# The last expert blocks of a mixture-of-experts layer: one block in each turn of the closing loop in place of two, with its halves in column halves of the PE array

**Profile.** How to read it: one execution, slowest core, us unless ns; L and a number is a source line. 1 busy time by engine, 2 the same in 40 slices (tenths; PEclk the granted TensorE clock), 3 DMA queues, 4 the chain that set the end, 5 groups by cost and what they waited for, 6 DMA issues and landing times.

```text
span 851.9 us, 11091 instructions
## 1 busy us (share of the span) xinstructions
PE 769.6 (90%) x4311; PEld 411.3 (48%) x4311; DVE 280.2 (33%) x614; ACT 148.3 (17%) x262; POOL 39.3 (5%) x60
## 2 busy tenths in 40 slices
PE   3899999988999998999999886989999998989874
PEld 2587486443554444955534342554555352533432
DVE  3121656853621539532222121222221221212016
ACT  1133232110312012301111010111121110111103
POOL 0000032323010000000000000000000000000000
PEclk9999999999999999999999998999999999989998
DMA  9975244656675288989899999999999999999981
GB/s 333 389 244 192 104 147 168 230 199 227 231 272 208 102 307 334 385 336 422 337 422 419 422 421 420 422 420 420 421 421 420 421 421 420 422 420 420 421 338 50
DMA packets 66132, 279.56 MB, mean 328 GB/s; under 512 B 6896, under 2 KB 8960, under 8 KB 41248
## 3 DMA queue, kind: packets, MB, share of 16 engines
q1 hardware_dynamic: 62592, 272.20, 80.2%
q0 software_dynamic: 1856, 4.79, 1.7%
q10 hardware_dynamic: 1632, 1.87, 0.7%
HBM read 277.23 MB, written 1.61 MB: 327 GB/s over the span
## 4 chain that ended last, share of the span: by engine, by line
PE 57%; DMA 25%; issue 7%; DVE 3%; SPq 2%; POOL 2%; ACT 2%; PEld 1%; PEldq 1%; DVEq 0%; ACTq 0%; POOLq 0%
PE bank L1908 18%; DMA up_homes<-in_w_exp_up 12%; DMA up_extra<-in_w_exp_up 9%; PE bank L1646 9%; PE bank L1939 5%; PE bank L1639 5%; PE bank L1891 3%; PE bank L1785 3%; PE bank L1959 3%; POOL lev_k L776 2%; PE bank L1607 2%; PE bank L1812 2%; DMA up_homes<-in_w_ada 1%; DMA up_homes<-in_w_sh_up 1%; PE bank L1591 1%
## 5 line engine op out<-in xcount | busy, mean ns | idle before, releaser
L1908 PE MATMUL bank<-up_homes,x_g 128*32 128x512 f32 (+2 forms) x1072 | 201.7, 620 | 24.8 <-DMA up_extra<-in_w_exp_up 13.8
L1908 PEld LDWEIGHTS bank<-up_homes,x_g 128*32 128x32 f32 (+2 forms) x1072 | 61.5, 122 | 123.4 <-issue 122.2
L1646 PE MATMUL bank<-up_homes,down_homes 128*128 128x512 f32 x256 | 112.5, 594 | 1.7 <-issue 1.7
L1939 PE MATMUL bank<-down_homes,hid_t 128*32 128x512 f32 (+2 forms) x584 | 91.0, 595 | 1.4 <-DMA down_homes<-in_w_exp_down 0.7
L1908 PE MATMUL bank<-up_extra,x_g 128*32 128x512 f32 (+1 forms) x288 | 85.2, 636 | 4.2 <-DMA up_homes<-in_w_exp_up 4.2
L1646 PEld LDWEIGHTS bank<-up_homes,down_homes 128*128 128x128 f32 x256 | 47.6, 190 | 61.5 <-issue 61.5
L1466 DVE TENSOR_TENSOR y_lo<-bank,y_hi 128x512 fp32r<-128x512 f32 x52 | 33.8, 686 | 104.0 <-ACT y_hi L989 104.0
L1456 DVE SCALAR_TENSOR_TENSOR hid<-silu_g,slot_gate,bank 128x256 f32<-128x256 f32 x26 | 12.5, 480 | 164.9 <-ACT silu_g L994 164.9
L1639 PE MATMUL bank<-down_homes,up_homes 128*128 128x256 f32 x224 | 49.3, 380 | 0.6 <-issue 0.6
L1959 PE MATMUL bank<-y_hi,put_back 128*128 128x512 f32 x108 | 44.6, 413 | 5.2 <-DVE y_lo L1466 3.4
L1939 PEld LDWEIGHTS bank<-down_homes,hid_t 128*32 128x32 f32 (+2 forms) x584 | 25.2, 115 | 47.6 <-issue 47.6
(11 more groups left out here) (278 smaller groups left out, 821.0 us busy)
## 6 DMA issues: line engine op xcount, KB each, us to landing
up_homes<-in_w_exp_gate SPq DMA_DIRECT2D x53, 1024.0 KB, 21.4
up_homes<-in_w_exp_up SPq DMA_DIRECT2D x53, 1024.0 KB, 23.8
down_homes<-in_w_exp_down SPq DMA_DIRECT2D x53, 1024.0 KB, 24.2
up_homes<-in_w_ada SPq DMA_DIRECT2D x12, 2048.0 KB, 9.4
up_homes<-in_w_in SPq DMA_DIRECT2D x12, 2048.0 KB, 9.3
up_extra<-in_w_exp_gate SPq DMA_DIRECT2D x11, 1024.0 KB, 22.0
up_extra<-in_w_exp_up SPq DMA_DIRECT2D x11, 1024.0 KB, 25.8
down_extra<-in_w_exp_down SPq DMA_DIRECT2D x11, 1024.0 KB, 24.2
```

The costliest lines, as they stand in the source:

```text
L1646: ins = mm(out[:, :], h_t[:, k, tok(h)], w[:, k, :], start=k == 0, stop=k == KD - 1)
L1908: yield mm(gu_bank[slots, :].rearrange("p (b n) -> p b n", b=2), x_g[:, k, st * QUAD + slots.start:st * QUAD + slots.stop], w[i][:, k], st ...
L1939: yield mm(y_bank[h][slots, :], hid_t[:, f, slots], w[i][:, f * D + h * BANK:f * D + (h + 1) * BANK], start=f == 0, stop=f == 1, **where)
```

**Starting point.**

| | before |
|---|---|
| time, median of 3 runs | 855.23 us (851.76 to 855.34) |
| profiled execution: span | 851.9 us |
| TensorE matmul busy (PE) | 769.6 us (90%) |
| VectorE, ScalarE busy | 280.2 us, 148.3 us |
| moved by DMA | 279.56 MB, mean 328 GB/s |
| gate loads of experts (1,024 KB each) | 53 + 11 |
| chain that ended last | PE 57%, DMA 25%, issue 7% |

**Computes.**

```python
idx = top_k(scores + b_router, 8)
gate = sum(one_hot(idx, 64) * wts[..., None], axis=-2)             # weight of each expert for each token
hid = silu(einsum('btd,edf->btef', h, w_exp_gate)) * einsum('btd,edf->btef', h, w_exp_up)   # d 1024, f 256
routed = einsum('btef,efd->btd', hid * gate[..., None], w_exp_down)
```

**Modification.** The loop takes one late item in each turn; its count is the number of late items, at least 1, in place of half of it rounded up. There is one pair of weight homes for it in place of two. The 64 slots of the item use 64 columns of the array, so gate and up run as two matmuls of 256 columns in the two column halves, and the two output halves of down likewise. The scatter takes 64 rows for each output half.

```diff
-            return eng.value_load(late_sets[0:1, 1:2], min_val=1, max_val=LATE_ITEMS // 2 - 1)
+            return eng.value_load(late_count[0:1, 0:1], min_val=1, max_val=LATE_ITEMS - 1)
...
             with sp.Fori(0, more) as t:
-                e = [sp.value_load(late_expert[0:1, bass.ds(t * 2 + i, 1)], min_val=0, max_val=N_EXP - 1) for i in range(2)]
+                e = sp.value_load(late_expert[0:1, bass.ds(t, 1)], min_val=0, max_val=N_EXP - 1)
                 sp.wait_ge(late_up_free, val(Count(t, 1, 1)))
-                for i in range(2):
-                    load_up(N_LOADS + i, e[i], late_up_in[i])
+                load_up(N_LOADS, e, late_up_in)
                 sp.wait_ge(late_down_free, val(Count(t, 1, 1)))
-                for i in range(2):
-                    load_down(N_LOADS + i, e[i], late_down_in[i])
+                load_down(N_LOADS, e, late_down_in)
...
-                    nc.scalar.activation(y_hi[:, h, :], y_bank[h][:, :], ACT.Copy).then_inc(late_y_hi_ready, 1)
+                    nc.scalar.activation(y_hi[own, h, :], y_bank[h][own, :], ACT.Copy).then_inc(late_y_hi_ready, 1)
...
-            nc.vector.tensor_scalar(late_sets[0:1, 0:1], b[0:1, 1:2], 1.0, 2.0, ALU.add, ALU.max)
+            nc.vector.tensor_scalar(late_count[0:1, :], b[0:1, 1:2], 0.0, 1.0, ALU.add, ALU.max)
...
-                for ins in up_tiles(0, [2, 2], loads):
-                    pass
+                pe.wait_ge(late_up_in, val(Count(t, 32, 32)))
+                for k in range(KD):
+                    mm(gu_bank[HALF:P, 0:DE], x_g[:, k, 0:HALF], w_late[:, k, 0], start=k == 0, stop=k == KD - 1, tile_position=(0, HALF))
+                    ins = mm(gu_bank[0:HALF, DE:2 * DE], x_g[:, k, 0:HALF], w_late[:, k, 1], start=k == 0, stop=k == KD - 1, tile_position=(0, 0))
                 ins.then_inc(late_up_done, 1)
...
-                for h in range(2):
-                    for ins in down_tiles(h, [2, 2], loads):
-                        pass
-                    ins.then_inc(late_y_done, 1)
+                for f in range(2):
+                    for h in range(2):
+                        ins = mm(y_bank[h][h * HALF:(h + 1) * HALF, :], hid_t[:, f, 0:HALF], w_late_down[:, f * D + h * BANK:f * D + (h + 1) * BANK],
+                                 start=f == 0, stop=f == 1, tile_position=(0, h * HALF))
+                        if f == 1:
+                            ins.then_inc(late_y_done, 1)
...
                 for g in range(G):
-                    for ins in scatter_tiles(0, g):
-                        pass
+                    for y in (y_hi, y_lo):
+                        for h in range(2):
+                            own = slice(h * HALF, (h + 1) * HALF)
+                            ins = mm(acc_bank[2 * g + h][:, :], put_back[own, 0, g, :], y[own, h, :], start=False, stop=True, skip_group_check=True)
                     ins.then_inc(late_scattered[g], 1)
                 late_gather(Count(t, 1, 1))
```

More of the change, by code:

```diff
@@ L336, in hybrid_layer @@
         late_expert = keep("late_expert", [1, LATE_ITEMS], I32)
-        late_sets = keep("late_sets", [1, 2], I32)
+        late_count = keep("late_count", [1, 1], I32)
         def con(name):
@@ L549, in hybrid_layer @@
         late_up_free, late_down_free = sem("late_up_free"), sem("late_down_free")
-        late_up_in = [sem("late_up_in0"), sem("late_up_in1")]
-        late_down_in = [sem("late_down_in0"), sem("late_down_in1")]
+        late_up_in, late_down_in = sem("late_up_in"), sem("late_down_in")
         late_pick_ready, late_gathered = sem("late_pick_ready"), sem("late_gathered")
@@ L581, in row, with late_item_count @@
             return v.partition_broadcast(P)
-        def late_set_count(eng):
+        def late_item_count(eng):
             eng.wait_ge(table_ready, 2)
-            return eng.value_load(late_sets[0:1, 1:2], min_val=1, max_val=LATE_ITEMS // 2 - 1)
+            return eng.value_load(late_count[0:1, 0:1], min_val=1, max_val=LATE_ITEMS - 1)
         block = ctx.enter_context(nc.Block())
@@ L711, in _ @@
             downs(loads_of(N_SETS - 1))
-            more = late_set_count(sp)
+            more = late_item_count(sp)
             with sp.Fori(0, more) as t:
-                e = [sp.value_load(late_expert[0:1, bass.ds(t * 2 + i, 1)], min_val=0, max_val=N_EXP - 1) for i in range(2)]
+                e = sp.value_load(late_expert[0:1, bass.ds(t, 1)], min_val=0, max_val=N_EXP - 1)
                 sp.wait_ge(late_up_free, val(Count(t, 1, 1)))
-                for i in range(2):
-                    load_up(N_LOADS + i, e[i], late_up_in[i])
+                load_up(N_LOADS, e, late_up_in)
                 sp.wait_ge(late_down_free, val(Count(t, 1, 1)))
-                for i in range(2):
-                    load_down(N_LOADS + i, e[i], late_down_in[i])
+                load_down(N_LOADS, e, late_down_in)
             sp.wait_ge(up_done, N_SETS)
@@ L1016, in late_pass @@
                 act.wait_ge(late_up_done, val(Count(t, 1, 1)))
-                nc.scalar.activation(silu_g[:, :], gu_bank[:, 0:DE], ACT.Silu).then_inc(late_silu_ready, 1)
+                nc.scalar.activation(silu_g[0:HALF, :], gu_bank[HALF:P, 0:DE], ACT.Silu).then_inc(late_silu_ready, 1)
                 act.wait_ge(late_turned, val(Count(t, 1, 1)))
-                nc.scalar.activation(hid_t[:, :, :], turn_bank[:, 0:2 * QUAD].rearrange("p (f s) -> p f s", f=2),
+                nc.scalar.activation(hid_t[:, :, 0:HALF], turn_bank[:, 0:2 * QUAD].rearrange("p (f s) -> p f s", f=2)[:, :, 0:HALF],
                                      ACT.Copy).then_inc(late_hid_t_ready, 1)
@@ L1046, in _ @@
             y_high(N_SETS - 1)
-            more = late_set_count(act)
+            more = late_item_count(act)
             act.wait_ge(hid_ready, N_SETS)
@@ L1424, in picks, with late_picks @@
                 nc.vector.tensor_copy(sel[:, :, :, 0:JOBS], job_weight[:, :, jobs].rearrange("p g (s i) -> p g s i", s=SETS)).then_inc(pick_ready, 1)
-            def late_picks(items):
+            def late_picks(item):
                 for g in range(G):
@@ L1430, in late_picks @@
                         pick[:, g, 0:JOBS, :].rearrange("p (i h) s -> p i (h s)", i=2), con("slot_no").unsqueeze(1).broadcast_to([P, 2, HALF]),
-                        late_place[:, g, items].unsqueeze(2).broadcast_to([P, 2, HALF]),
+                        late_place[:, g, item].unsqueeze(2).broadcast_to([P, 2, HALF]),
                         ALU.is_equal)
-                nc.vector.tensor_copy(sel[:, :, 0, 0:JOBS].rearrange("p g (i h) -> p g i h", i=2),
-                                      late_weight[:, :, items].unsqueeze(3).broadcast_to([P, G, 2, 2])).then_inc(late_pick_ready, 1)
+                nc.vector.tensor_copy(sel[:, :, 0, 0:1], late_weight[:, :, item]).then_inc(late_pick_ready, 1)
             def gather_out(j):
@@ L1470, in late_pass @@
                 dve.wait_ge(late_slot_summed, val(Count(t, 1, 1)))
-                for i in range(JOBS):
-                    own_rows = slice(i * SLOTS, (i + 1) * SLOTS)
-                    nc.vector.tensor_copy(slot_gate[own_rows, 0:1], slot_sum[own_rows, 0:1, i])
+                nc.vector.tensor_copy(slot_gate[:, 0:1], slot_sum[:, 0:1, 0])
                 nc.vector.tensor_copy(slot_tok[:, 0:1], slot_sum[:, 0:1, JOBS]).then_inc(late_slot_ready, 1)
@@ L1478, in late_pass @@
                 dve.wait_ge(late_silu_ready, val(Count(t, 1, 1)))
-                nc.vector.scalar_tensor_tensor(hid[:, :], silu_g[:, :], slot_gate[:, 0:1], gu_bank[:, DE:2 * DE], ALU.mult, ALU.mult).then_inc(late_hid_ready, 1)
+                nc.vector.scalar_tensor_tensor(hid[0:HALF, :], silu_g[0:HALF, :], slot_gate[0:HALF, 0:1], gu_bank[0:HALF, DE:2 * DE], ALU.mult, ALU.mult).then_inc(late_hid_ready, 1)
                 dve.wait_ge(late_turned, val(Count(t, 1, 1)))
-                late_picks(bass.ds(t * 2 + 2, 2))
+                late_picks(bass.ds(t + 1, 1))
                 for h in range(2):
+                    own = slice(h * HALF, (h + 1) * HALF)
                     dve.wait_ge(late_y_hi_ready, val(Count(t, 2, h + 1)))
-                    nc.vector.tensor_tensor(y_lo[:, h, :], y_bank[h][:, :], y_hi[:, h, :].bitcast(F32), ALU.subtract).then_inc(late_y_lo_ready, 1)
+                    nc.vector.tensor_tensor(y_lo[own, h, :], y_bank[h][own, :], y_hi[own, h, :].bitcast(F32), ALU.subtract).then_inc(late_y_lo_ready, 1)
             nc.vector.tensor_copy(sel[:, :, :, JOBS], con("tok_no").unsqueeze(2).broadcast_to([P, G, SETS]))
@@ L1495, in _ @@
             b = awaited(("late_before",))
-            nc.vector.tensor_scalar(late_sets[0:1, 0:1], b[0:1, 1:2], 1.0, 2.0, ALU.add, ALU.max)
+            nc.vector.tensor_scalar(late_count[0:1, :], b[0:1, 1:2], 0.0, 1.0, ALU.add, ALU.max)
             taken(("late_before",), nc.vector.tensor_copy(first_late[:, :], b[0:N_EXP, 0:1]))
-            nc.vector.tensor_scalar(late_sets[0:1, 1:2], late_sets[0:1, 0:1], 1, None, ALU.logical_shift_right)
```

(29 more changed lines are left out.)

**After the run.** New time over old: 1.012, so slower.

The changed kernel took 863.44 us (median of 4 runs, 861.49 to 865.67) against 853.98 us for the kernel before (median of 4 runs, 851.76 to 855.34); the ratio is 1.012, 95% interval 1.0096 to 1.0144. It is slower by 1.2%, about 10 us.

The account below looks back on a forecast made before the run. The prediction took the number of serial loop turns as deciding: second gate and up near 835.1, another 11.5 us to first accumulators near 846.6, about 10 us later, then the same close. Forecast 865 us, 1.1% slower, range 858 to 871.

Parts of the forecast that it names:

- two items were there: Late-item loop: the two lowest-ranked experts were assumed to be late items, so the changed loop takes two turns.
- that case: Late-item loop: one lowest expert empty, one turn, half the matmuls, 3 MB less; ends near 847 us; chance of faster 0.11.
- The weights of the second item stay hidden: Second turn's weight loads: 3 MB issued from about 822 land by about 830, before gate and up near 835.1.
- Gate and up 4.4 us for a turn: Gate and up matmuls of one item in a loop turn: 4.4 us, taken as half of 8.80.
- Scatter 1.9 us: Scatter in the first turn, part of the added serial pass before the second turn: 1.9 us.
- About 1 us for the jump back: Loop end, between the first and second turn: about 1 us added for jumping back.
- The other pieces of a turn 10.4 us: Serial turn: silu to down 2.2, down 1.8, y copies 2.1, next gather 3.5, its last copy 0.8 us.
- The first accumulators at 846.6 us, 10 us later: Loop end: 11.5 us after second gate and up near 835.1, first finished accumulators near 846.6, against 836.81.
- The same close behind it: Kernel end after the first finished accumulators: same close as in the kernel before, no time added.

**Why the prediction was right, and where its sum was not.**

The main cause of the slower time is that the loop now runs twice, and each turn is one serial chain. With the second turn left out the kernel took 844.97 us, 0.9909 of the time before; with it, 863.44 us, 1.012 of it. The second turn costs about 18 us by the times (16.1 by the traces), the smaller first turn gives some 8 back, and 10 remain. The prediction (two turns, 865 us, range 858 to 871) named this cause. Its step that two items were there was an assumption: no row of the trace before tells one item from two, and with one turn the kernel ends below the time before (the prediction priced that case at 847 us). The trace of the changed kernel shows two turns, so the assumption held.

In what follows the loop is the time from its first slot sums (the small matmuls that open a turn) to VectorE's first read of an accumulator, and the tail is the time from there to the end. In the trace before they took 20.06 and 15.09 us, in the trace of the changed kernel 26.39 and 17.64.

- *The weights of the second item stay hidden.* Right. Its gate and up weights were issued at 820.00 and 820.43 us and took 4.8 and 6.8 us, so they had landed by about 827.2, and TensorE came to them at 831.55, held then by ScalarE's copy of the gathered tokens. With both items' weights loaded ahead (and the loop written out as two turns) the kernel took 865.86 us, no less than the 863.65 us of the written-out kernel with the single home. The loops of their two traces were 32.41 and 30.99 us long, with much of each at half clock. If every piece that half clock stretched there is put at its length in the changed kernel's trace, both loops come to about 26.1 us (an estimate), so the single home costs nothing in the loop either.
- *Gate and up 4.4 us for a turn.* Too long: 3.67. The prediction halved 8.80 us, part of which ran at a granted clock of 0.53 and 0.62; a full set's gate and up took 7.00 us at full clock. The halves themselves do what the sum assumed. With the halves undone the kernel took 879.0 us, about 12 us more. The Trainium skill says in "TensorEngine Tiling (Array Packing)", Key Properties, that different tiles can load weights and multiply in parallel; 3.67 against 7.03 us for one item agrees with it.
- *Scatter 1.9 us.* Too long: 1.2. The 64-row scatters of the two output halves lie in different rows of the array and run side by side, which the prediction had not counted. With both in the same 64 rows the scatter took 2.24 us.
- *About 1 us for the jump back.* None is seen: the slot sums of the second turn began at 830.63 us, right behind the gather, and with the two turns written out the kernel took 863.65 us against 863.44.
- *The other pieces of a turn 10.4 us.* Measured 10.5, so they were right together. The next gather was put at 3.5 us (837.52 to 841.05); in the trace before it ended at 841.20, and in the first turn of the changed kernel it took 3.73.
- *The first accumulators at 846.6 us, 10 us later.* Measured 842.06, or 843.1 without the 1.1 us by which this trace was ahead already at 383 us. Gate and up, the scatter and the jump back make up this difference of 3.5 us: the first turn took 15.45 us in place of 17.7, and from the second gate and up to the first read it was 10.5 in place of 11.5.
- *The same close behind it.* This step failed in the changed kernel's trace: the tail was 17.64 us against 15.09. The last gather ran at a granted clock of 0.50 (7.03 us in place of 3.73), and ScalarE, which must copy its result first, came to the last norm 2.6 us late. The prediction had no term for half clock, and had called the gather at the end of the turn a cost of the first turn alone.

So the total was near because two errors cancelled: about 3.5 us too much in the loop, 2.6 too little behind it. That is luck in part. Where half clock fell inside the loop instead, as in the trace with the two turns written out, the tail kept its 15.11 us and the loop took 30.99, against the 29.85 that the prediction's sum gives.

Where the half clock falls differs from trace to trace. In the changed kernel it fell on the last gather, and with one turn only on the only gather. With the two turns written out, and again with both items' weights loaded ahead, it fell on the first gather and the second gate and up. With the last gather left out it fell on little more than the last scatter. With so little of it or none loop and tail together took 41.7 to 41.8 us in the traces with two turns, with it 44.0 to 47.5. With 15 idle matmuls put into the waits of TensorE in each turn the granted clock stayed at 1.00 to the end of the last gather in the one trace, and the time was 861.82 us, ratio 1.0091 against 1.012. The intervals overlap. That the sparse turns bring the half clock fits the traces but isn't proven, and a sparse stretch isn't always followed by it: in the changed kernel's first turn TensorE was busy for 0.14 us of the 2 from 824 to 826, and the gather behind it kept 1.00. The Trainium skill, in "TensorE: Matmul & The Clock Gate", What's actually happening, says that the throttled level is the default and that activity releases it; the trace with idle matmuls agrees, since the level was 1.00 until TensorE's last gather was done and 0.50 from 848 us on, where it had no work.

How much of the remaining 6.6 us (41.7 us of loop and tail with two turns and hardly any half clock, against 35.15 before, which itself lost about 1.8 to half clock) each serial piece has was not isolated by a run. By the trace, the turn of 15.45 us holds the next gather with its copy (4.5 us) and 11 us of gate and up, activation, turning, down, copies and scatter. Using half of the array doesn't shorten the VectorE and ScalarE pieces much: silu took 0.38 us for the 64 partitions of one item and 0.39 for the 128 of two.

**What to carry to other kernels.**

A turn whose pieces wait for each other costs its chain, not its busy time. Here splitting two items that shared a turn cost about 10 us because the number of turns grew from one to two; packing the array gave some of it back, in the TensorE pieces. Before halving a duration from a row, look at the granted clock of that stretch. Work at the end of a loop that prepares the next turn is also done after the last one, and can hold the engine that reads its result: here it cost 2.6 us when the gather took 7.03 us at half clock, and nothing that shows at full clock.

**What the runs showed that was not expected.**

- The same 32 gather matmuls took 3.73 us or 7.03 us, depending on the granted clock, and the place of the half clock moved between traces of nearly the same code.
- Scatters of 64 rows each in different row halves: 8 matmul records in 1.2 us, where 8 of 128 rows took 2.09 us and 8 of 64 rows in the same row half 2.24 us.
- The stretch before the changed code varies as well: `late_place` (a VectorE operation of the routing) came at 382.8 us in the trace of the changed kernel and at 386.9 in one whose code differs only in the loop at the end; over the first 386 us their granted clocks were 0.99 and 0.98. Of 13 runs of the kernel before, the eight with a mean granted clock of 0.975 to 0.978 took 850.75 to 853.27 us, and the three with 0.965 to 0.967 took 855.33 to 858.34. Differences of 2 us are settled by the stretch in the trace, if at all, and not by four runs.
